# A bias added on DVE in PSUM in place of a matmul with a diagonal

### What does this kernel compute?

```python
for window, dil in ((128, 1), (512, 4), (2048, 16)):
    n = window // (2 * dil)
    idx = t[:, None] + jnp.arange(-n, n + 1) * dil
    dist = jnp.abs(pq[:, :, None] - positions[:, idx]).astype(jnp.float32)
    s = jnp.einsum('bqhd,bqkhd->bhqk', qb, k[:, idx]).astype(jnp.float32) * 64 ** -0.5
    s = s - slopes[None, :, None, None] * dist[:, None]
    s = jnp.where(valid[None, None], s, -jnp.inf)
    lse = jax.nn.logsumexp(s, axis=-1)
    ...
# the three branches are merged with softmax(lse) as weights
```

### What was edited?

In groups with odd G the diagonal matmul of the second head (`hh` = 1) is left out, and the score matmuls write its bank first. DVE then adds the distances times the slope to that bank (`distances`, PSUM bank 3), and the exponentials of these groups wait for it with a semaphore `bias`. DVE's order: the distances of odd group m = N + 1 stand before the taking of bank N. Three waits for semaphore S become waits for P.

```diff
@@ -438,7 +438,7 @@
             bs = slice(b * 1024, (b + 1) * 1024)
             e.dma_start(out=cqnT[:, :, bs], in_=lat_d[:, 0:3, bs]).then_inc(sem("lat%d" % b), 16)
         e.dma_start(out=kpeT, in_=lat_d[:, 5, :]).then_inc(sem("pel"), 16)
-        e.wait_ge(sem("S"), 176)
+        e.wait_ge(sem("P"), 176)
         for p in range(2):
             e.dma_start(out=qpe[p], in_=lat_d[:, 6 + p, :]).then_inc(sem("pel"), 16)
         for c in range(4):
@@ -527,11 +527,11 @@
                 e.wait_ge(sem("dabs"), len(DISTS))
             e.tensor_copy(out=kL[0].rearrange("p (j r i) -> p j r i", r=16, i=8), in_=kT[p % 2].rearrange("p (r j i) -> p j r i", r=16, j=32)).then_inc(sem("kL0"), 1)
 
-        e.wait_ge(sem("S"), 176)
+        e.wait_ge(sem("P"), 176)
         for hp in range(2):
             e.dma_start(out=wq[hp], in_=w_qup[:, :, hp * 512:hp * 512 + 256]).then_inc(sem("wup"), 16)
             e.dma_start(out=wkv[hp], in_=w_kvup[:, :, hp * 512:(hp + 1) * 512]).then_inc(sem("wup"), 16)
-        e.wait_ge(sem("S"), 192)
+        e.wait_ge(sem("P"), 192)
         e.dma_start(out=wmkv, in_=w_mkv).then_inc(sem("wmkv"), 16)
         e.wait_ge(sem("gkvb"), 16)
         for dst, src in ((wg_bf, w_gate), (wu_bf, w_up)):
@@ -611,6 +611,7 @@
         def scores(p, o, g):
 
 
+
             G, L = 48 * p + 16 * o + g, DORDER[o]
             blocks, n, off = GROUPS[L][g]
             if G >= 2:
@@ -622,14 +623,15 @@
                 e.wait_ge(sem("qkT%d" % (p % 2)), 32 * (p // 2 + 1))
             if L < 2 and g == 0:
                 e.wait_ge(sem("kL%d" % L), p + 1)
-            for hh in range(2):
+            for hh in range(2 - G % 2):
                 e.matmul(out=ps[2 * (G % 2) + hh][:, 0:n], lhsT=negsl[:, 2 * p + hh, :], rhs=dist[:, off:off + n], start=True, stop=False,
                          skip_group_check=True)
             for j, sq, u0, nu, m0, col in blocks:
                 for hh in range(2):
                     rows = slice(hh * 64, hh * 64 + 64)
                     ins = e.matmul(out=in_units(ps[2 * (G % 2) + hh][:, col:col + 64 * nu], L), lhsT=(kT[p % 2] if L == 2 else kL[L])[rows, j * 128:(j + 1) * 128],
-                                   rhs=units(qT[p % 2][rows, :], L, sq, u0, nu), start=False, stop=True, skip_group_check=True)
+                                   rhs=units(qT[p % 2][rows, :], L, sq, u0, nu), start=(G % 2 == 1 and hh == 1 and col == 0), stop=True,
+                                   skip_group_check=True)
             ins.then_inc(sem("S"), 1)
 
         def products(p, o, g):
@@ -1037,6 +1039,8 @@
         def exps(p, o, g):
             G = 48 * p + 16 * o + g
             n = GROUPS[DORDER[o]][g][1]
+            if G % 2 == 1:
+                e.wait_ge(sem("bias"), G // 2 + 1)
             e.wait_ge(sem("S"), G + 1)
             e.activation(out=Pt[G % 3][:, :, 0:n], in_=psum[:, 1024 * (G % 2):1024 * (G % 2) + 1024].rearrange("p (h c) -> p h c", h=2)[:, :, 0:n],
                          func=AF.Exp, scale=0.125).then_inc(sem("P"), 1)
@@ -1372,6 +1376,14 @@
                     ins = e.tensor_tensor(out=dst, in0=dst, in1=src, op=ALU.add)
             ins.then_inc(sem("ev"), 1)
 
+        def distances(p, o, g):
+
+            G = 48 * p + 16 * o + g
+            blocks, n, off = GROUPS[DORDER[o]][g]
+            e.wait_ge(sem("S"), G + 1)
+            e.scalar_tensor_tensor(out=ps[3][:, 0:n], in0=dist[:, off:off + n], scalar=-8.0 * A_SLOPES[2 * p + 1], in1=ps[3][:, 0:n],
+                                   op0=ALU.mult, op1=ALU.add).then_inc(sem("bias"), 1)
+
         def merged(p, c):
             e.wait_ge(sem("rec"), 4 * p + c + 1)
             if p >= 1:
@@ -1390,6 +1402,10 @@
                             for i_ in range(2):
                                 e.wait_ge(sem("%s%d" % (n, i_)), 64)
                         e.wait_ge(sem("lst0"), 64)
+                    N = 24 * p + i
+                    for m in ((0, 1) if N == 0 else (N + 1,)):
+                        if m < 96:
+                            distances(m // 24, m % 24 // 8, 2 * (m % 8) + 1)
                     take_bank(p, o, bank)
                     if p > 0 and i in (2, 5, 8, 11):
                         merged(p - 1, (i - 2) // 3)
```

### Where does the old version spend its time?

One profiled execution on the slowest core, in us unless ns is written; L12 is line 12 of the kernel. 1 busy time (PEld: TensorE's weight loads), 2 busy tenths in 40 slices (PEclk: granted clock), 3 DMA queues, 4 the chain that ended last, 5 costly groups with the idle time before them and its releaser, 6 DMA issues.

```text
span 2654.2 us, 42133 instructions; the slowest of 8 cores (2645.0 to 2654.2 us)
## 1 busy us (share of the span) xinstructions
PE 2506.9 (94%) x14600; PEld 1096.9 (41%) x14600; DVE 1583.4 (60%) x1798; ACT 1366.4 (51%) x1811; POOL 263.9 (10%) x390
## 2 busy tenths in 40 slices
PE   5999989998999999999986999999999999999998
PEld 2444434444333334333333444444444444444443
DVE  6656555555899996999973444444444444444433
ACT  3454457776887875888864332333333233332321
POOL 1000011110000000010110211102021110202120
PEclk9999999999999999999987999999999999999999
DMA  9745264547993002020014424333242433323241
GB/s 201 203 130 151 88 159 93 97 81 183 114 115 53 5 9 44 13 80 13 24 36 155 127 72 143 104 105 124 74 143 72 148 99 111 120 77 123 73 141 65
DMA packets 148027, 263.37 MB, mean 99 GB/s; under 512 B 60128, under 2 KB 101088, under 8 KB 145248
## 3 DMA queue, kind: packets, MB, share of 16 engines
q0 software_dynamic: 37552, 120.09, 19.4%
q1 hardware_dynamic: 110272, 140.59, 18.5%
HBM read 240.18 MB, written 65.54 MB: 115 GB/s over the span
## 4 chain that ended last, share of the span: by engine, by line
PE 78%; DVE 8%; issue 5%; ACT 5%; DMA 3%; SPq 0%; DVEq 0%; another core or an unknown queue 0%; ACTq 0%; POOL 0%; POOLq 0%
PE psum L946 11%; PE psum L923 10%; PE psum L931 9%; PE psum L736 7%; PE psum L601 7%; PE psum L710 6%; PE psum L831 4%; PE psum L715 4%; DVE arena L1463 3%; PE psum L626 3%; PE psum L652 2%; PE psum L854 2%; PE psum L899 2%; PE psum L631 2%; PE psum L597 2%
## 5 line engine op out<-in xcount | busy, mean ns | idle before, releaser
L1463 DVE TENSOR_TENSOR arena<-arena 128x2048 f32<-128x2048 f32 x240 | 555.1, 2313 | 42.2 <-ACT arena L1121 20.1
L1121 ACT ACTIVATE arena<-psum 128x1024 bf16<-128x1024 f32 x512 | 496.6, 1023 | 117.0 <-PE psum L715 106.1
L1219 ACT ACTIVATE arena<-psum 128x512 f32<-128x512 f32 x176 | 104.9, 596 | 470.0 <-PE psum L923 469.8
L923 PE MATMUL psum<-arena 128*128 128x512 bf16 x1408 | 334.3, 380 | 5.8 <-DMA arena<-wu_bf 4.5
L931 PE MATMUL psum<-arena 128*128 128x512 bf16 x1408 | 333.3, 380 | 0.0
L946 PE MATMUL psum<-arena 128*128 128x512 bf16 x1408 | 315.6, 379 | 0.0
L1560 DVE SCALAR_TENSOR_TENSOR arena<-arena,psum 128x512 f32<-128x512 f32 x176 | 121.0, 687 | 321.1 <-ACT arena L1219 319.2
L710 PE MATMUL psum<-arena 128*128 128x512 bf16 x1024 | 266.3, 379 | 13.8 <-ACT arena L1121 11.4
L736 PE MATMUL psum<-arena 128*128 128x512 bf16 x1024 | 265.5, 381 | 11.4 <-ACT arena L1076 10.2
L601 PE MATMUL psum<-arena 128*128 128x512 bf16 x960 | 219.6, 385 | 15.0 <-DVE arena L1296 7.6
L1041 ACT ACTIVATE arena<-psum 128x896 bf16<-128x896 f32 (+2 forms) x192 | 177.6, 929 | 78.8 <-PE psum L631 78.6
(11 more groups left out here) (146 smaller groups left out, 2861.4 us busy)
## 6 DMA issues: line engine op xcount, KB each, us to landing
arena<-wg_bf POOLq DMA_DIRECT2D x176, 256.0 KB, 3.0
arena<-wu_bf POOLq DMA_DIRECT2D x176, 256.0 KB, 3.1
arena<-x SPq DMA_DIRECT2D x64, 512.0 KB, 6.1
out<-arena SPq DMA_DIRECT2D x32, 512.0 KB, 3.0
lat_d<-arena SPq DMA_DIRECT2D x8, 1024.0 KB, 6.3
wg_bf<-w_gate POOLq DMA_DIRECT2D x1, 5632.0 KB, 52.5
wu_bf<-w_up POOLq DMA_DIRECT2D x1, 5632.0 KB, 104.6
wd_bf<-w_down POOLq DMA_DIRECT2D x1, 5632.0 KB, 157.1
```

The costliest lines, as they stand in the source:

```text
L923: ins = e.matmul(out=ps[j % 2], lhsT=wgu[J % 3][:, 0, c, :], rhs=hgF[:, c, :], start=(c == 0), stop=(c == 7))
L1121: e.activation(out=PT5[G % 3][:, kt % 2, :], in_=psum[:, SLOT_OF[q, kt] % 3 * 1024:SLOT_OF[q, kt] % 3 * 1024 + 1024], func=AF.Exp, scale=S ...
L1463: e.tensor_tensor(out=accD, in0=accD, in1=PT5[G % 3].rearrange("p a b -> p (a b)"), op=ALU.add).then_inc(sem("ad"), 1)
```

### How fast was the old version?

| | |
|---|---|
| median of 3 runs | 2660.33 us (2659.01 to 2889.44) |
| profiled execution, its own time | 2655.53 us |
| span of its slowest core | 2654.2 us (8 cores: 2645.0 to 2654.2) |
| granted PE clock, mean of a core | 0.984 to 0.988 |
| PE busy over the span | 2506.9 us, 94% |
| DVE busy | 1583.4 us, 60% |
| ACT busy | 1366.4 us, 51% |
| 500 to 550 us, in the dilated attention: PE / DVE / ACT busy | 48.12 / 26.96 / 39.64 us |

### What did the forecast say?

The prediction took PE to bound the dilated attention. Pair growths of 44 x 0.23, 32 x 0.35 and 20 x 0.28 summed to 27 us, with 4 us more for merges, giving 2690 us, range 2662 to 2716.

### What happened to the run time?

The kernel now needs 1.6% more time.

The kernel takes 2705.83 us at the median of 4 runs (2695.14 to 3042.16) against 2660.82 us before; the ratio is 1.0158, 95% interval 1.0087 to 1.0230. It is slower; whether by more than 2% these runs don't settle. All that follows reads the profiled execution of 2695.14 us, in which every core was granted 0.985 to 0.987.

A forecast was written before the change was run, and what follows sets the result against it.

The forecast's parts named there:

- within 2%: Forecast outcome for the whole kernel: time within 2% of before, chance 0.86; faster by over 2% 0.02, slower 0.12.
- a DVE step in series would cost more than the matmuls give back: Odd groups of the dilated attention: PE stalls some 0.5 us and gets 0.21 to 0.27 us back.
- The growth of a full pair: Pairs of 512 columns in the dilated attention: each of 44 pairs grows by about 0.23 us.
- The slack of 0.34 us: Odd groups: time from ACT's end at 547.12 to PE taking the products at 547.46, 0.34 us.
- The pairs of 384 columns: Dilated attention: less slack there since PE covers less, so each of 32 pairs grows by an estimated 0.35 us.
- those of 448: Pairs of 448 columns in the dilated attention: each of 20 pairs grows by an estimated 0.28 us.
- The 4 us for DVE's merges: Where DVE merges (12 times), the next distances come late, an estimated 4 us more.
- the fear that DVE would be late behind its bank additions in every pair: Case to the slow side in the dilated attention: DVE late in every pair, kernel over 2715 us.
- the even groups stay covered: Dilated attention: ACT finishes the even groups' exponentials before PE has done the next scores.
- PE alone bounds the stage before the change: Dilated attention: PE bounds it, repeating a pair of groups every 2.90 us without a gap.
- the 96 matmuls are worth 18 us if nothing else ends later: Removed distance matmuls, 96 of 384, more likely 0.21 us each: 18 us of PE time.
- the forecast's way to 2642 us: Strongest opposing case: DVE's step hides wholly behind products and scores, and the removed matmuls give back 18 us.

### Why the prediction came close, and which terms were off

The main cause: DVE's addition stands in series between the scores of each odd group and their exponentials, and adds 0.85 us (0.70 us of work and, between the end on one engine and the start that it releases on the next, a hand-over of 0.15) to a chain that had less than 0.2 us to spare, so that PE waits for the exponentials once in nearly every pair of groups: 93 times, 62.1 us, against 13 times and 5.1 us before. The stage went from 269.7 to 308.9 us, which is 39.2 of the 39.6 us between the two profiled spans. Four runs show it. With DVE adding to half of the columns only, the step became 0.27 us shorter and a full pair of groups 0.27 us shorter (2680.4 us in all). With the first head's exponentials taken while DVE adds the second head's distances, nothing left out, the kernel took 2670.8 us, 0.2% over before. With the same DVE instructions moved to a place where ACT doesn't wait for their result, it took 2674.9 us, and over the first pair of heads, where DVE has no merges, four of six cores were as fast as before the change (66.4 to 67.6 us, against 67.3 before and 76.9 with the change). With the 96 matmuls put back and DVE's step kept, it took 2718.8 us.

The forecast was 2690 us, within 2%; the profiled execution took 2695.1 us and the median of all runs was 2705.8. The ratio to before is 1.0158 with an interval of 1.0087 to 1.0230, so "within 2%" is likely and not settled.

- That a DVE step in series would cost more than the matmuls give back: right, and shown.
- The growth of a full pair (two groups of 512 columns), forecast at 0.23 us, was 0.45 us. This is the term that was mis-sized. The slack of 0.34 us was read from the end of ACT's instruction to the start of PE's, but 0.15 us of it is the hand-over that PE has to wait out, so 0.19 us were to be had; and the new hand-over from DVE to ACT took 0.15 us, where the distance from PE to ACT (0.11 us) had been taken as its size. So 0.85 us added, less 0.19 of slack, less 0.21 given back by the shorter odd scores: 0.45 us. The Trainium skill, page Perfetto Trace Analysis, section Per-engine timelines, says that the time a semaphore takes to reach the other engine lies outside the windows that the profiler reports; this trace agrees, with 0.11 us from PE to ACT or DVE (the end on PE is modelled), 0.15 from DVE to ACT and 0.15 from ACT to PE between an end and the start that it releases. How much of these gaps is the semaphore, no run here shows.
- The pairs of 384 columns grew by 0.45 us (2.39 to 2.84) where 0.35 was forecast, those of 448 by 0.31 (2.81 to 3.12) where 0.28 was. With these, 44 x 0.45 + 32 x 0.45 + 20 x 0.31 gives 40 us, and the stage grew by 39.2; the forecast had 27 and 4 for merges. That the sum came so near with its largest term at half is in part luck: the 4 us that did not come stood in for some of the 10 us that the full pairs lacked.
- The 4 us for DVE's merges did not come: a 384-column pair with a merge went from 2.77 to 3.21 us, 0.44, no more than one without. DVE stood idle before 89 of its 96 steps. So the fear that DVE would be late behind its bank additions in every pair did not come true either.
- That the even groups stay covered: right in the change, since PE's waits come once in a pair.
- That PE alone bounds the stage before the change, and that the 96 matmuls are worth 18 us if nothing else ends later: wrong in its first half, and the forecast's way to 2642 us with it. With the matmuls left out and nothing put in their place the kernel took 2658.6 us, 0.11% less (interval 0 to 0.22%). In the trace before, the exponentials of an even group were ready 0.02 us before PE came for them: PE's loop and the loop through the even exponentials were equally long within 0.02 us, and to shorten one alone gave nothing. The same matmuls are worth 0.21 us a pair once DVE's step has made the loop through the odd scores the longest (3.56 us with them, 3.35 without).
- PE's busy share, 48.12 of 50 us before, hid this. The Trainium skill, page Trainium Kernel Development and Optimization, section Performance Expectations, calls matmul busy time a bad metric for the distance to the limit, because matmuls are pipelined. The runs agree that it misleads, though here by another way, the second loop: without the 96 matmuls PE was busy for 45.96 of 50 us, at nearly the same time.

What is left open: with DVE's step kept but taken out of the series the kernel is still 16 us slower than with the matmuls left out and no step at all (2674.9 against 2658.6 us). The trace puts this down to merges that come late and hold up ACT, and with it the exponentials, and to PE's clock, which fell to half six times in that stage (an estimated 5 us); no run of its own tests it.

### What carries over to other kernels?

When work is moved from a busy engine to an idle one, ask first whether the new step stands between a producer and a consumer that were already back to back: its length and one more hand-over then go into the loop, less only the slack that is there, however idle the engine is. Read slack as the gap between two instructions less the hand-over of some 0.15 us that stays in it, and look for a second loop of the same length before counting on the saving. If such a step is wanted, let the consumer begin with the half that does not need it: here that took back 34.9 of 39.2 us.

### What did the runs show of the hardware?

An operation of DVE with two bf16 operands in SBUF stood for as long as a copy by POOL from SBUF to SBUF beside it: 4.03 us for 448 columns, next to a copy of 3.60 us that had begun 0.05 us earlier; the same operation with one operand in PSUM never took over 0.70 us in 96, with the same copies in its stage. All six copies in the stage had such a step beside them, each of 4.03 us, on all eight cores. The Trainium skill, page SBUF — State Buffer, section Who interferes with whom, states this: a DVE instruction with two SBUF inputs contends with a GpSimd instruction that reads SBUF, over a pair of ports that is locked for one of them at a time; one with at most one SBUF input, outside the 2-port modes, does not. Both halves agree with these rows.

With DVE's step beside the merges, PE stood for 1.47 to 1.68 us at a time, and in four places its granted clock was at 0.50 (1.2 GHz) soon after, from 447.92 to 451.33 us for one, where the scores' matmuls of 192 columns took 0.50 us for four in place of 0.34. With waits of some 0.65 us in every pair, as in the change, the clock stayed at 1.00 from 380 to 665 us on a core whose records are whole.

The in-place addition in PSUM took 0.70 us for 512 columns and 0.43 for 256, so an estimated 1.04 ns a column and 0.16 us fixed; ACT's exponential from PSUM took 1.02 us for 1024 columns and 0.60 for 512.
